# Reordering the opening stage of an eight-core streaming encoder step: high halves, squares, weight splits and identity products

## The chip, the cores and the metric

The kernel runs on the eight cores of one Trainium2 chip. Every core works on its own 128 of the 1024 prompt frames and nothing is exchanged between cores, so all eight run the same program on different data. The metric is the device time of one execution in microseconds (us), which is that of the slowest core; lower is better.

## The reference

One step of a two-layer encoder is computed, in fp32. Layer 0 is a Conformer convolution module followed by a SwiGLU feed-forward, layer 1 is windowed attention followed by a second feed-forward. The change touches the start of layer 0, cut here to its core:

```python
def rms_norm(x, g):
    y = x * rsqrt(mean(x * x, axis=-1, keepdims=True) + 1e-6)
    return y * g

def conv_glu_in(h, w_pw1, b_pw1):          # h: frames x 1024, w_pw1: 1024 x 2048
    a, gate = split(h @ w_pw1 + b_pw1, 2)
    return a * sigmoid(gate)

# layer 0
h = rms_norm(x, g_mix[0])
g = conv_glu_in(h, w_pw1, b_pw1)           # the input of the depthwise convolution
c = depthwise_conv31(pad(g, 30)) + b_dw    # causal, one filter of 31 taps per channel
x = x + silu(layer_norm(c)) @ w_pw2 + b_pw2
x = x + swiglu_ffn(rms_norm(x, g_ffn[0]))
# layer 1: attention with per-head norm, distance penalty and sinks, then a second feed-forward
```

## The kernel before, in words

**Layout.** Channels lie on the 128 partitions, in eight groups (`KD = 8`); frames lie along the free dimension. A core holds its 128 frames and those before them that it needs: 286 columns (`NE`) in the opening stage, later 256. Weights come as 176 tiles of 128 x 1024 fp32 (512 KB each) in the fixed order of `TAGS`: for each group c of the convolution first the tile of the gate ("g", c), then that of the linear half ("a", c), so that ("g", 0), ("a", 0), ("g", 1), ... are weights 0, 1, 2, ...

**Split products.** A value is split into a rounded high half and the rest, the low half; a product is high x high + high x low + low x high, thus 24 matmuls for a tile. ScalarE makes the high half of a weight (`hi(n)`, line 665) and VectorE the low half (`low(n)`, line 882); both go into a ring of five (`SPLIT`, `AHEAD`), and the raw tiles into another ring of five (`RAW`). The load of weight n on SyncE's queue (line 630) waits until `low(n - 5)` is done, since it overwrites that raw tile.

**Opening stage.** x comes in four pairs of groups (`x_in`, lines 632 and 635). ScalarE's `norm(0, ...)` (lines 667 to 680) takes the pairs in turn: it waits for the pair, writes two high halves (line 673), then one square of the whole pair (line 677); after the first pair it also does `hi(0)`. Then come `hi(1)` to `hi(4)`, then `factors(0)` (lines 681 to 687, logarithm and exponential, which give the factor 1/rms as `rs`), a table load (line 701) and the loop over c. VectorE makes the low halves of x (line 887) and the low halves of weights 0 to 4. GpSimd adds the four squares in two additions (`squares(0)`, line 1202) and leaves the last to TensorE (`STRAIGHT`). TensorE spins 14 products of identities (line 465), does tile ("g", 0) (`proj` with `fresh`, lines 336 to 355: eight products with the high half of x, each waiting for its own group, eight with the low half of the weight, eight with the low half of x), then `mean(0)` (lines 409 to 420: products of the sums with a matrix of ones, four in fp32), then ("a", 0), ("g", 1), ("a", 1).

**The loop over the groups c.** VectorE scales the gate out of PSUM (line 892), ScalarE takes the sigmoid (line 705), GpSimd multiplies by a mask (line 1212), VectorE scales the linear half (line 892), multiplies (line 944) and adds the carried state (line 947). Then 16 shifted copies of 32 partitions each are made for the depthwise convolution: eight on VectorE (`spread`, line 913), five on ScalarE (line 713), three on GpSimd (line 1220). With them and the filter tile `dw` TensorE does `taps(c)` (line 477, 64 products). TensorE's order is ("g", c), ("a", c), taps(c - 1): the copies of group 0 are first wanted after ("a", 1). In this loop ScalarE does `hi` of two weights per group after the sigmoid, and VectorE the two `low`, one ahead of the linear half and one ahead of `spread`.

Each engine works through its own list in order and waits on semaphores; nothing plans at run time.

Of the kernel before, what the change touches and what calls it, by code (L numbers as in the profile page):

```python
# [13 lines left out]
KD = D // P  # L14
# [16 lines left out]
NE = PAD + NT  # L31
# [5 lines left out]
N_OF = (NE, NT, NK, NQ)  # L37


STRAIGHT = (0, 3)  # L40


def sums_done(e):

    return sum(2 if i in STRAIGHT else 3 for i in range(e + 1))

# [10 lines left out]


BLOCKS = D // P


def ffn_order(l):
# [63 lines left out]
def build(nc):  # L128
# [18 lines left out]
    with ExitStack() as ctx:  # L147
# [177 lines left out]
        def _(pe):  # L325
# [10 lines left out]
            def proj(tag, c0, n, hi, lo, fresh=None):  # L336

                m = N_AT[tag]
                b = take(tag)
                o = ps[:, b, 0:n]  # L340
                wh, wl = whi[wslot(m)], wlo[wslot(m)]
                cols = [slice(P * k, P * (k + 1)) for k in range(KD)]
                pe.wait_ge(w_hi, m + 1)
                for k in range(KD):
                    if fresh:
                        pe.wait_ge(fresh[0], fresh[2] + k + 1)
                    product(o, wh, cols[k], hi[:, k, c0:c0 + n], start=(k == 0))
                    if not fresh:
                        product(o, wh, cols[k], lo[:, k, c0:c0 + n])
                pe.wait_ge(w_lo, m + 1)  # L350
                for k in range(KD):
                    ins = product(o, wl, cols[k], hi[:, k, c0:c0 + n], stop=(not fresh and k == KD - 1))
                if fresh:
                    for k in range(KD):
                        pe.wait_ge(fresh[1], fresh[2] + k + 1)
                        ins = product(o, wh, cols[k], lo[:, k, c0:c0 + n], stop=(k == KD - 1))
                ins.then_inc(t_full, 1)
# [50 lines left out]
            def mean(e):  # L408

                b = take(("mean", e))  # L410
                w = N_OF[e]
                pe.wait_ge(ss_ready, sums_done(e))
                for z in range(2):
                    ins = nc.tensor.matmul(ps[:, b, 0:w], ones_d[:], ssum[:, z, 0:w], start=(z == 0), stop=(z == 1 and e not in STRAIGHT))  # L414
                if e in STRAIGHT:
                    pe.wait_ge(sq_ready, 4 * (e + 1))
                    for z in range(2):
                        ins = nc.tensor.matmul(ps[:, b, 0:w], ones_d[:], sq[:, 3, z, 0:w], start=False, stop=(z == 1))
                ins.then_inc(t_full, 1)

            def norm(e, tag, c0, n):
# [203 lines left out]
        def _(sp):  # L625
# [12 lines left out]
            for n in range(2, NW):  # L638
                if TAGS[n] == ("G", 0, 0):

                    sp.wait_ge(st_copied, KD)
                    sp.dma_start(conv_d, st[:]).then_inc(out_done, 16)
                load(n)
                if n in (3, 6):
                    k = n // 3 - 1
                    sp.dma_start(dw[k][:].rearrange("p g u m -> p (g u m)"), dw_d[k]).then_inc(dw_in[k], 16)
                c = (n - 2 * AHEAD + 1) // 2
                if n == 2 * c + 2 * AHEAD - 1 and 2 <= c < KD:
                    full(sp, ("cv", c - 2))
                    sp.dma_start(dw[c % 2][:].rearrange("p g u m -> p (g u m)"), dw_d[c]).then_inc(dw_in[c % 2], 16)  # L650
# [7 lines left out]
        def _(act):  # L658
# [35 lines left out]
            nc.scalar.preload_act_table_set("natural_log_exp_and_others")  # L694
            act.wait_ge(consts, 8)
            act.wait_ge(small_in, 16)
            norm(0, lambda j: act.wait_ge(x_in[j], 16), lambda j: hi(0) if j == 0 else None)
            for n in range(1, AHEAD):
                hi(n)
            factors(0)  # L700
            nc.scalar.preload_act_table_set("sigmoid_and_others")
# [1 line left out]
            for c in range(KD):  # L703
                freed(act, ("g", c))
                nc.scalar.activation(sg[c % 2][:], sg[c % 2][:], ACT.Sigmoid, bias=col(C_B1 + KD + c)).then_inc(sig_ready, 1)
                hi(N_AT["g", c] + AHEAD)
                hi(N_AT["a", c] + AHEAD)
                if c >= 2:
                    full(act, ("cv", c - 2))
                act.wait_ge(gx_whole, c + 1)  # L710
                for g, z in BY_ACT:
                    dst, src = shifted(c, g, z)
                    nc.scalar.activation(dst, src, ACT.Copy).then_inc(xs_act, 1)  # L713
                if c == 3:
                    act.wait_ge(c0_moved, 1)
                    center_sq(0)
# [160 lines left out]
        def _(dve):  # L877
# [18 lines left out]
            for k in range(KD):  # L896
                x_low(0, k)
                if k == 1:
                    low(0)
            for n in range(1, AHEAD):  # L900
                low(n)
            dve.wait_ge(rest_in, 16)
            nc.vector.tensor_scalar(nsink[:], small[:, C_SINK:C_SINK + NH + 4], -1.0, None, ALU.mult).then_inc(neg_ready, 1)
# [28 lines left out]
            for c in range(KD):  # L932
# [2 lines left out]
                    shift()  # L935
                if c >= 2:
                    merge(c - 2)
                low(N_AT["g", c] + AHEAD)
                if c:
                    dve.wait_ge(gx_ready, c)  # L940
                times_rs(ta[:], ("a", c), NE)
                dve.wait_ge(sig_masked, c + 1)
# [3 lines left out]
                dve.wait_ge(gx_ready, c + 1)  # L946
                nc.vector.tensor_tensor(gx[:, c, S0:S0 + PAD], gx[:, c, S0:S0 + PAD],  # L947
                                        small[:, C_ST + PAD * c:C_ST + PAD * (c + 1)], ALU.add).then_inc(gx_whole, 1)
                if c == KD - 1:
                    spread(c)  # L950
                    merge(KD - 2)
                low(N_AT["a", c] + AHEAD)
                if c < KD - 1:
                    spread(c)
            merge(KD - 1)
            def minus_mean(k):
# [222 lines left out]
        def _(pool):  # L1179
# [12 lines left out]
            def squares(e):  # L1192

                n = N_OF[e]
                if e:
                    full(pool, ("mean", e - 1))
                for j in range(1, 3 if e in STRAIGHT else 4):
                    pool.wait_ge(sq_ready, 4 * e + j + 1)
                    if j > 1:
                        pool.wait_ge(ss_ready, (sums_done(e - 1) if e else 0) + j - 1)  # L1200
# [146 lines left out]
```

## Time and profile before

| | |
|---|---|
| runs shown | 554.52, 556.48 and 624.1 us; median 556.48 us |
| the profiled execution | 554.13 us, of which the slowest core's span, first to last instruction, 552.2 us (core 2) |
| spans of the eight cores | 543.8 to 552.2 us |
| busy, share of core 2's span | TensorE 96%, VectorE 74%, ScalarE 56%, GpSimd 9% |
| memory traffic | 102.74 MB, mean 186 GB/s |

The three runs are whole executions; the profile below is of one other execution, on its slowest core. Busy shares are averages over stages with different limits, and the wait that ends last in a stage is what sets it. The granted clock of TensorE is given as a share of its upper level of 2.4 GHz: 1.00 is that level and 0.50 is the lower one, 1.2 GHz. A mean between them means that a stretch holds some of both.

### The profile page before, as it was taken

What the parts mean: (1) busy time and instruction counts of PE and PEld (TensorE: products, weight loads), DVE (VectorE), ACT (ScalarE), POOL (GpSimd) and SP (SyncE); (2) the same over time, 40 slices, a digit from 0 to 9 for tenths busy, and PEclk for the clock granted to TensorE, in tenths of its full rate; (3) what the DMA queues carried; (4) which work ended last, traced back from release to release, by engine and by line L of the source; (5) the groups of instructions that cost most, each with busy time, mean ns of one, the idle gap of its engine ahead of it and who ended that gap; (6) DMA issues with size and microseconds to landing.
All of it is one profiled execution on the core that took longest, in us unless ns stands there. A gap on an engine that the chain in (4) does not pass through costs nothing.

```text
span 552.2 us, 10990 instructions; the slowest of 8 cores (543.8 to 552.2 us)
## 1 busy us (share of the span) xinstructions
PE 532.1 (96%) x4446; PEld 509.8 (92%) x4446; DVE 408.8 (74%) x729; ACT 312.0 (56%) x520; POOL 48.5 (9%) x80
## 2 busy tenths in 40 slices
PE   6989999798999999999999999978999999999998
PEld 6968887698999999999999999967999999999997
DVE  4677878669776777777555557996878999998662
ACT  6654545685644445445344457886447666666450
POOL 3132534203000000000001110000010000000000
PEclk8889999999999999999999999998999999999999
DMA  8945543306876656666665586300864888878870
GB/s 224 335 157 165 169 163 116 96 13 216 238 238 192 184 177 190 187 192 188 188 183 177 183 292 198 100 1 1 251 207 158 271 287 255 251 261 244 259 220 18
DMA packets 29889, 102.74 MB, mean 186 GB/s; under 512 B 3440, under 2 KB 5488, under 8 KB 29696
## 3 DMA queue, kind: packets, MB, share of 16 engines
q1 hardware_dynamic: 28512, 98.77, 57.5%
q10 hardware_dynamic: 1328, 3.29, 1.9%
q8 instruction: 35, 0.57, 0.4%
q14 instruction: 14, 0.11, 0.1%
HBM read 100.81 MB, written 1.46 MB: 185 GB/s over the span
## 4 chain that ended last, share of the span: by engine, by line
PE 89%; DVE 6%; ACT 2%; DMA 1%; issue 1%; SPq 0%; DVEq 0%; ACTq 0%
PE ps L334 78%; PE ps L477 5%; PE ps L465 2%; DMA x<-x_d 1%; DVE wlo L882 1%; DVE xs L913 1%; DVE sco L1121 1%; PE ps L414 1%; DVE ptl L1136 1%; PE ps L551 1%; PE ps L597 0%; ACT xhl L673 0%; ACT pth L840 0%; DVE sco L1131 0%; PE ps L577 0%
## 5 line engine op out<-in xcount | busy, mean ns | idle before, releaser
L882 DVE TENSOR_TENSOR wlo<-raw,whi 128x1024 fp32r<-128x1024 f32 x176 | 216.8, 1235 | 78.5 <-ACT whi L665 77.9
L665 ACT ACTIVATE whi<-raw 128x1024 fp32r<-128x1024 f32 x176 | 185.1, 1055 | 133.8 <-PE ps L334 126.0
L334 PE MATMUL ps<-xhl,whi 128*128 128x256 f32 (+3 forms) x1440 | 250.9, 307 | 3.6 <-ACT xhl L673 2.3
L334 PEld LDWEIGHTS ps<-xhl,whi 128*128 128x128 f32 x1440 | 209.7, 190 | 8.6 <-ACT xhl L673 3.8
L334 PE MATMUL ps<-xhl,wlo 128*128 128x160 f32 (+3 forms) x928 | 173.5, 266 | 0.0
L334 PEld LDWEIGHTS ps<-xhl,wlo 128*128 128x128 f32 x928 | 147.5, 192 | 0.0
L334 PE MATMUL ps<-hid,whi 128*128 128x256 f32 (+1 forms) x528 | 108.1, 303 | 0.0
L334 PE MATMUL ps<-hid,wlo 128*128 128x256 f32 (+1 forms) x352 | 91.7, 260 | 0.0
L334 PEld LDWEIGHTS ps<-hid,whi 128*128 128x128 f32 x528 | 87.1, 189 | 0.0
L334 PEld LDWEIGHTS ps<-hid,wlo 128*128 128x128 f32 x352 | 66.8, 190 | 0.0
L477 PE MATMUL ps<-xs,dw 128*32 128x256 f32 (+1 forms) x512 | 31.0, 396 | 3.6 <-DVE xs L913 3.6
L477 PEld LDWEIGHTS ps<-xs,dw 128*32 128x32 f32 (+1 forms) x512 | 17.2, 114 | 15.2 <-issue 6.7
L1202 POOL TENSOR_TENSOR ssum<-sq 128x572 f32<-128x572 f32 (+3 forms) x4 | 5.3, 1330 | 264.4 <-ACT sq L778 156.5
L913 DVE COPY xs<-gx 32x284 f32<-32x284 f32 x64 | 26.9, 420 | 1.9
L892 DVE TENSOR_TENSOR t<-ps,rs 128x256 f32<-128x256 f32 x44 | 18.7, 424 | 11.2 <-PE ps L334 9.0
L465 PE MATMUL ps<-ident 128*128 128x128 f32 x130 | 18.9, 308 | 4.8 <-DVE mn L1121 2.5
L465 PEld LDWEIGHTS ps<-ident 128*128 128x128 f32 x130 | 17.8, 220 | 5.4 <-DVE mn L1121 3.0
L1026 DVE TENSOR_REDUCE t<-ps 128x160 f32<-128x320 f32 x44 | 21.3, 484 | 0.6 <-PE ps L334 0.6
L713 ACT ACTIVATE xs<-gx 32x284 f32<-32x284 f32 (+1 forms) x40 | 17.5, 437 | 6.0 <-DVE gx L947 5.2
L765 ACT ACTIVATE hid<-af 128x256 fp32r<-128x256 f32 (+1 forms) x44 | 16.3, 370 | 7.6 <-DVE af L1013 7.1
L1013 DVE TENSOR_TENSOR af<-sl,t 128x256 f32<-128x256 f32 (+1 forms) x44 | 16.5, 376 | 5.3 <-DVE t L892 0.5
L759 ACT ACTIVATE sl<-t 128x256 f32<-128x256 f32 (+1 forms) x44 | 16.0, 364 | 5.8 <-DVE t L1026 3.8
(158 smaller groups left out, 496.2 us busy)
## 6 DMA issues: line engine op xcount, KB each, us to landing
raw<-w_d SPq DMA_DIRECT2D x176, 512.0 KB, 4.6
dw<-dw_d SPq DMA_DIRECT2D x8, 512.0 KB, 5.1
bias<-bias_d ACTq DMA_DIRECT2D x1, 2048.0 KB, 10.1
x<-x_d SPq DMA_DIRECT2D x4, 286.0 KB, 7.3
y_d<-x SPq DMA_DIRECT2D x8, 80.0 KB, 3.7
sbias<-sbias_d ACTq DMA_DIRECT2D x1, 320.0 KB, 6.7
conv_d<-st SPq DMA_DIRECT2D x1, 240.0 KB, 2.2
small<-small_d SPq DMA_DIRECT2D x1, 209.0 KB, 10.1
```

The lines of the kernel that those rows point to most:

```text
L334: return nc.tensor.matmul(o, w[:, wc], src, start=start, stop=stop)
L465: nc.tensor.matmul(ps[:, 4, 0:P], ident[:], ident[:], start=True, stop=True)
L477: ins = nc.tensor.matmul(ps[Q * g:Q * (g + 1), b, 0:NT], dw[c % 2][r, g, u, :], xs[c % 2][r, g, SHIFTS * u:SHIFTS * u + NT], start=(u == 0 ...
L665: nc.scalar.activation(whi[wslot(n)][:], raw[n % RAW][:], ACT.Copy).then_inc(w_hi, 1)
L713: nc.scalar.activation(dst, src, ACT.Copy).then_inc(xs_act, 1)
L759: nc.scalar.activation(sl[ft % 2][:, 0:n], t1[ft % 2][:, 0:n], ACT.Silu).then_inc(sl_ready, 1)
L765: nc.scalar.activation(hid[l][:, ft, 0, :], af[ft % 2][:, 0:n], ACT.Copy).then_inc(ah_ready, 1)
L882: nc.vector.tensor_tensor(wlo[wslot(n)][:], raw[n % RAW][:], f(whi[wslot(n)][:]), ALU.subtract).then_inc(w_lo, 1)
L892: nc.vector.tensor_tensor(dst, ps[:, bank(key), 0:n], rs[:, c0:c0 + n], ALU.mult).then_inc(free(key), 1)
L913: nc.vector.tensor_copy(dst, src).then_inc(xs_dve, 1)
L1013: nc.vector.tensor_tensor(af[ft % 2][:, 0:n], sl[ft % 2][:, 0:n], t2[ft % 2][:, 0:n], ALU.mult).then_inc(a_ready, 1)
L1026: nc.vector.tensor_reduce(dst, both, mybir.AxisListType.X, ALU.add).then_inc(free(key), 1)
```

## The change

- ScalarE: the six high halves of the second to fourth pair of x come one after another, and the squares of these pairs follow them. `hi(4)` moves from ahead of `factors(0)` to behind the sigmoid of group 0. `hi(6)` moves behind ScalarE's five copies of group 0.
- VectorE: for group 0, `low(4)`, `low(5)` and `low(6)` all move behind `spread(0)`; before, `low(4)` stood ahead of the gate, `low(5)` ahead of the linear half and `low(6)` ahead of the copies.
- GpSimd and TensorE: for the first norm GpSimd adds one pair of squares (one addition in place of two), and `mean(0)` has six products instead of four. The other three norms keep their sums (`POOL_SUMS`; norm 3 had two additions and keeps them).
- TensorE: in tile ("g", 0) three identity products are put ahead of the product of group 2, and one each ahead of groups 4 and 6 (`FILL`).
- SyncE: the first filter tile is loaded after weight 4 (before: after weight 3), the second after weight 7 (before: after weight 6).

```diff
@@ -37,12 +37,12 @@
 N_OF = (NE, NT, NK, NQ)
 
 
-STRAIGHT = (0, 3)
+POOL_SUMS = (1, 3, 3, 2)
 
 
 def sums_done(e):
 
-    return sum(2 if i in STRAIGHT else 3 for i in range(e + 1))
+    return sum(POOL_SUMS[:e + 1])
 
 
 
@@ -59,6 +59,7 @@
 
 
 BLOCKS = D // P
+FILL = {2: 3, 4: 1, 6: 1}
 
 
 def ffn_order(l):
@@ -343,6 +344,8 @@
                 pe.wait_ge(w_hi, m + 1)
                 for k in range(KD):
                     if fresh:
+                        if tag == ("g", 0) and k in FILL:
+                            spin(FILL[k])
                         pe.wait_ge(fresh[0], fresh[2] + k + 1)
                     product(o, wh, cols[k], hi[:, k, c0:c0 + n], start=(k == 0))
                     if not fresh:
@@ -411,11 +414,11 @@
                 w = N_OF[e]
                 pe.wait_ge(ss_ready, sums_done(e))
                 for z in range(2):
-                    ins = nc.tensor.matmul(ps[:, b, 0:w], ones_d[:], ssum[:, z, 0:w], start=(z == 0), stop=(z == 1 and e not in STRAIGHT))
-                if e in STRAIGHT:
-                    pe.wait_ge(sq_ready, 4 * (e + 1))
+                    ins = nc.tensor.matmul(ps[:, b, 0:w], ones_d[:], ssum[:, z, 0:w], start=(z == 0), stop=(z == 1 and POOL_SUMS[e] == 3))
+                for j in range(1 + POOL_SUMS[e], 4):
+                    pe.wait_ge(sq_ready, 4 * e + j + 1)
                     for z in range(2):
-                        ins = nc.tensor.matmul(ps[:, b, 0:w], ones_d[:], sq[:, 3, z, 0:w], start=False, stop=(z == 1))
+                        ins = nc.tensor.matmul(ps[:, b, 0:w], ones_d[:], sq[:, j, z, 0:w], start=False, stop=(j == 3 and z == 1))
                 ins.then_inc(t_full, 1)
 
             def norm(e, tag, c0, n):
@@ -641,8 +644,8 @@
                     sp.wait_ge(st_copied, KD)
                     sp.dma_start(conv_d, st[:]).then_inc(out_done, 16)
                 load(n)
-                if n in (3, 6):
-                    k = n // 3 - 1
+                if n in (4, 7):
+                    k = (n - 4) // 3
                     sp.dma_start(dw[k][:].rearrange("p g u m -> p (g u m)"), dw_d[k]).then_inc(dw_in[k], 16)
                 c = (n - 2 * AHEAD + 1) // 2
                 if n == 2 * c + 2 * AHEAD - 1 and 2 <= c < KD:
@@ -694,8 +697,16 @@
             nc.scalar.preload_act_table_set("natural_log_exp_and_others")
             act.wait_ge(consts, 8)
             act.wait_ge(small_in, 16)
-            norm(0, lambda j: act.wait_ge(x_in[j], 16), lambda j: hi(0) if j == 0 else None)
-            for n in range(1, AHEAD):
+            for k in range(KD):
+                if k % 2 == 0:
+                    act.wait_ge(x_in[k // 2], 16)
+                nc.scalar.activation(xh[:, k, 0:NE], x_of(0, k), ACT.Copy, scale=col(C_G["mix0"] + k)).then_inc(xh_ready, 1)
+                if k == 1:
+                    nc.scalar.activation(sq[:, 0, :, 0:NE], x_pair(0, 0), ACT.Square).then_inc(sq_ready, 1)
+                    hi(0)
+            for j in range(1, 4):
+                nc.scalar.activation(sq[:, j, :, 0:NE], x_pair(0, j), ACT.Square).then_inc(sq_ready, 1)
+            for n in range(1, AHEAD - 1):
                 hi(n)
             factors(0)
             nc.scalar.preload_act_table_set("sigmoid_and_others")
@@ -703,14 +714,19 @@
             for c in range(KD):
                 freed(act, ("g", c))
                 nc.scalar.activation(sg[c % 2][:], sg[c % 2][:], ACT.Sigmoid, bias=col(C_B1 + KD + c)).then_inc(sig_ready, 1)
+                if c == 0:
+                    hi(AHEAD - 1)
                 hi(N_AT["g", c] + AHEAD)
-                hi(N_AT["a", c] + AHEAD)
+                if c:
+                    hi(N_AT["a", c] + AHEAD)
                 if c >= 2:
                     full(act, ("cv", c - 2))
                 act.wait_ge(gx_whole, c + 1)
                 for g, z in BY_ACT:
                     dst, src = shifted(c, g, z)
                     nc.scalar.activation(dst, src, ACT.Copy).then_inc(xs_act, 1)
+                if c == 0:
+                    hi(N_AT["a", c] + AHEAD)
                 if c == 3:
                     act.wait_ge(c0_moved, 1)
                     center_sq(0)
@@ -897,7 +913,7 @@
                 x_low(0, k)
                 if k == 1:
                     low(0)
-            for n in range(1, AHEAD):
+            for n in range(1, AHEAD - 1):
                 low(n)
             dve.wait_ge(rest_in, 16)
             nc.vector.tensor_scalar(nsink[:], small[:, C_SINK:C_SINK + NH + 4], -1.0, None, ALU.mult).then_inc(neg_ready, 1)
@@ -935,8 +951,8 @@
                     shift()
                 if c >= 2:
                     merge(c - 2)
-                low(N_AT["g", c] + AHEAD)
                 if c:
+                    low(N_AT["g", c] + AHEAD)
                     dve.wait_ge(gx_ready, c)
                 times_rs(ta[:], ("a", c), NE)
                 dve.wait_ge(sig_masked, c + 1)
@@ -946,11 +962,15 @@
                 dve.wait_ge(gx_ready, c + 1)
                 nc.vector.tensor_tensor(gx[:, c, S0:S0 + PAD], gx[:, c, S0:S0 + PAD],
                                         small[:, C_ST + PAD * c:C_ST + PAD * (c + 1)], ALU.add).then_inc(gx_whole, 1)
+                if c in (0, KD - 1):
+                    spread(c)
+                if c == 0:
+                    low(AHEAD - 1)
+                    low(N_AT["g", c] + AHEAD)
                 if c == KD - 1:
-                    spread(c)
                     merge(KD - 2)
                 low(N_AT["a", c] + AHEAD)
-                if c < KD - 1:
+                if 0 < c < KD - 1:
                     spread(c)
             merge(KD - 1)
             def minus_mean(k):
@@ -1194,7 +1214,7 @@
                 n = N_OF[e]
                 if e:
                     full(pool, ("mean", e - 1))
-                for j in range(1, 3 if e in STRAIGHT else 4):
+                for j in range(1, 1 + POOL_SUMS[e]):
                     pool.wait_ge(sq_ready, 4 * e + j + 1)
                     if j > 1:
                         pool.wait_ge(ss_ready, (sums_done(e - 1) if e else 0) + j - 1)
```

## Rows read from the trace of the kernel before

All rows are of core 2, the slowest, where they name no other. Lines of a timeline hold: start in us, length in us, engine, line, operation, output <- input, shape, count, and in brackets the idle time of the engine before it and what ended that.

**Rows 1.** The page's chain of work that ended last, share of the span by engine.
```profile
PE 89%; DVE 6%; ACT 2%; DMA 1%; issue 1%; SPq 0%; DVEq 0%; ACTq 0%
```
**Rows 2.** Spans and granted clock by core.
```profile
core 5: 551.4 us, clock 0.991
```
**Rows 3.** Timeline of TensorE's matmuls, 0 to 48 us.
```profile
2.30 5.69 PE L465 MATMUL ps<-ident 128*128 128x128 f32 x28 [2.30 <-POOL ones_h L1190]
...
12.84 2.11 PE L334 MATMUL ps<-xhl,wlo 128*128 128x286 f32 x8
...
17.98 1.13 PE L418 MATMUL ps<-sq,ones_d 128*128 128x286 f32 x4
18.73 2.46 PE L334 MATMUL ps<-xhl,whi 128*128 128x286 f32 x16
...
27.30 1.21 PE L334 MATMUL ps<-xhl,wlo 128*128 128x286 f32 x8
31.00 5.33 PE L477 MATMUL ps<-xs,dw 128*32 128x256 f32 x64 [2.50 <-DVE xs L913]
...
42.73 3.66 PE L477 MATMUL ps<-xs,dw 128*32 128x256 f32 x64
```
**Rows 4.** Waits, 0 to 31 us: total, times, longest.
```profile
PE ps L334 <- ACT xhl L673: 1.8, 3, 0.9
```
**Rows 5.** Stretches: length; busy us (count) of PE, PEld, DVE, ACT, POOL; granted clock; DMA; GB/s.
```profile
10.50:17.20 6.70, 6.22 (x22) 5.48 (x23) 5.99 (x6) 5.27 (x9) 2.62 (x2) 0.50 1.00 317
...
31.00:34.30 3.30, 3.29 (x32) 1.88 (x36) 1.75 (x3) 2.43 (x3) 0.47 (x1) 0.50 0.17 68
```
**Rows 6.** Timeline of ScalarE, 0 to 48 us.
```profile
8.59 0.96 ACT L673 ACTIVATE xhl<-x,small 128x286 fp32r<-128x286 f32 x2 [0.85 <-DMA x<-x_d]
9.46 0.67 ACT L677 ACTIVATE sq<-x 128x572 f32<-128x572 f32 x1
...
16.40 1.06 ACT L665 ACTIVATE whi<-raw 128x1024 fp32r<-128x1024 f32 x1 [0.23 <-DMA raw<-w_d]
19.41 1.06 ACT L665 ACTIVATE whi<-raw 128x1024 fp32r<-128x1024 f32 x1 [1.96 <-DMA raw<-w_d]
20.38 0.48 ACT L684 ACTIVATE rs<-ps,eps 128x286 f32<-128x286 f32 x1
...
22.65 0.54 ACT L705 ACTIVATE sg<-sg,small 128x286 f32<-128x286 f32 x1
```
**Rows 7.** Timeline of VectorE, 0 to 48 us.
```profile
10.58 3.86 DVE L887 SCALAR_TENSOR_TENSOR xhl<-x,small,xhl 128x286 fp32r<-128x286 f32 x4 [0.47 <-ACT xhl L673]
...
25.86 0.52 DVE L944 SCALAR_TENSOR_TENSOR gx<-ta,small,sg 128x286 f32<-128x286 f32 x1
...
26.52 1.22 DVE L882 TENSOR_TENSOR wlo<-raw,whi 128x1024 fp32r<-128x1024 f32 x1
27.65 3.14 DVE L913 COPY xs<-gx 32x284 f32<-32x284 f32 x8
...
36.32 3.13 DVE L913 COPY xs<-gx 32x284 f32<-32x284 f32 x8
```
**Rows 8.** The tile x, 0 to 36 us: its later loads with their first and last issue, and all its landings.
```profile
L635 SPq DMA_DIRECT2D x<-x_d x3: 424/432/440, 1.7 to 2.6; - x3
...
DMA to landing us min/median/max: 3.5/7.3/8.2
```
**Rows 9.** The raw weight tiles, 0 to 36 us: from issue to landing.
```profile
DMA to landing us min/median/max: 4.0/9.0/12.7
```
**Rows 10.** Timeline of GpSimd, 0 to 45 us.
```profile
10.28 1.41 POOL L1202 TENSOR_TENSOR ssum<-sq 128x572 f32<-128x572 f32 x1 [8.03 <-ACT sq L677]
...
23.35 0.47 POOL L1212 TENSOR_TENSOR sg<-sg,small 128x158 f32<-128x158 f32 x1 [10.09 <-ACT sg L705]
```
**Rows 11.** Timeline of group 7 of the convolution, 88 to 110 us.
```profile
95.05 3.02 DVE L913 COPY xs<-gx 32x284 f32<-32x284 f32 x8
95.08 1.51 POOL L1220 COPY xs<-gx 32x284 f32<-32x284 f32 x3 [3.07 <-DVE gx L947]
```

## The prediction, made before the changed kernel was timed

> **What bounds the kernel now.** I read the chain of waits first, for the engine that sets the end: TensorE holds 89% of it [rows 1], so time is won where TensorE idles or runs at its lower clock. The cores come next: the slowest span is 552.2 us, and core 5 follows at 551.4 [rows 2], so a gain that core 2 alone has counts for 0.8 us at most. The remaining views are of the opening of core 2, where three losses are to be seen.
>
> First, TensorE's timeline: the 64 products of taps(0) start at 31.00 after 2.50 us of idling, released by a VectorE copy, though tile ("a", 1) ended at 28.51 (27.30 + 1.21) [rows 3]. Second, the clock: 0.50 from 10.5 to 17.2 and again from 31.0 to 34.3 [rows 5]. The first fall came among three waits for high halves of x, 1.8 us together [rows 4], the second during taps(0), right after the 2.50 us. Taps(0) took 5.33 us, taps(1) at the full level 3.66 [rows 3]. Third, ScalarE's timeline shows why VectorE was late: `hi(4)` waited 1.96 us for its raw tile and started at 19.41; the rms factor came behind it at 20.38 and the sigmoid at 22.65 [rows 6]. On VectorE one weight split more stood ahead of the copies, 1.22 us at 26.52 [rows 7].
>
> Everything later on TensorE follows taps(1), which started at 42.73 [rows 3] without a wait. So I work out when taps(1) starts afterwards; the rest shifts by as much, if nothing later is tied to an absolute time.
>
> **The change part by part.**
>
> *High halves ahead of squares.* The last pair of x landed by 10.8 (issue 2.6, longest landing 8.2 [rows 8]). With no square between, its two copies (0.96 a pair [rows 6]) end at 11.75. The squares (0.67 each) follow to 13.75, `hi(1)` ends at 14.8; ("a", 0) wants it at 16.8, its low half 2 us later: covered. If that cover were gone, the 1.06 of `hi(1)` would be on the path. `hi(2)` and `hi(3)` wait for their raw tiles as before, the latter starting at 16.40 [rows 6].
>
> *Identities between products.* 14 of them, 28 records, took 5.69 us [rows 3], 0.41 each, so five take 2.0 at most; 1.8 us of waits lay there [rows 4]. I take 0 to 0.4 on the path, and 0.15 as the value, as most of it fits: the eight high products end at 11.9.
>
> *The clock.* No row shows whether five identities keep it up. Between 7.8 and 17.2 us everything else is the same, and the bounds are the two levels: eight products with 2.11 us of busy time at the lower level against 1.21 at the upper [rows 3]. I take the upper, since the stream that lost the clock was one with gaps of up to 0.9 us [rows 4], and identities now lie in these. The remaining 16 products then take 2.1 and end at 14.0. At the lower level they would end at about 15.7.
>
> *One GpSimd sum, six products in the mean.* A sum takes 1.41 [rows 10]. The one left starts after the second square at 12.4 and is done at 13.95; the second sum and its wait are gone. Two fp32 products more cost between 0.75 (17.98 to 18.73) and 1.13 [rows 3]; I take 0.95, six make 2.9, and ("a", 0) starts at 16.8 where it was 18.73: 1.9 earlier. VectorE's last four low halves of x took 3.86 beside the two sums [rows 7]; now only one sum is left, starting when they are nearly done. They are wanted from 13.0 on: no cost.
>
> *Tiles ("a", 0), ("g", 1), ("a", 1)* took 18.73 to 28.51, 9.8 [rows 3], and now end at 26.6.
>
> *`hi(4)` behind the sigmoid.* `factors(0)` starts at 17.46 (16.40 + 1.06, `hi(3)`), the mean being ready at about 16.9. From there to the sigmoid 2.27 passed (20.38 to 22.65 [rows 6]): 19.75. The mask started 0.70 after it and took 0.47 [rows 6, 10]: 20.9. The linear half is out of PSUM by 20.6 (("a", 0) ends at 20.1). The product `gx`, at 25.86 before [rows 7], comes at 20.95.
>
> *Copies ahead of splits.* From `gx` to what followed the state addition 0.66 passed (25.86 to 26.52), and the eight copies took 3.14 [rows 7]: 21.6 to 24.75, where they ended at 30.79. ScalarE's copies stand behind `hi(4)` and `hi(5)` and end at about 24.6. Taps(0) is now released before TensorE comes to it: it starts at 26.6, without idling and so at the upper clock, and ends at 30.2 instead of 36.33.
>
> *What is late next.* Three splits of 1.22 (3.66) now stand behind the copies, ahead of group 1's gate. Before, from the end of group 0's copies (30.79) to the end of group 1's (39.45) 8.66 passed [rows 7]. So group 1's copies end at 24.75 + 3.66 + 8.66 = 37.05, and taps(1) starts 0.2 later, at 37.25; TensorE arrives at 36.6 (30.2 + 6.4, two tiles being 36.33 to 42.73) and idles 0.65. Taps(1) comes 5.5 earlier. For the weights the debt is covered: `low(5)` ends at 27.2 and ("g", 2) and ("a", 2) start from 30.2 on. The loads of weights 9 to 11 wait for these splits, thus start at 26.0 to 28.4 and land within 12.7 [rows 9], by 41.1; weight 9 is wanted at about 54. If that cover were gone, the split pair of 2.3 us would be on the path.
>
> *Filter tiles later in SyncE's queue.* The first takes the place of weight 4, which landed at 19.41 [rows 6]; wanted at 26.6, it costs nothing. The second stands one load later, behind `low(2)`, which ends near 17.5, and lands by 31 [rows 9], wanted at 37.25.
>
> *Sum.* Core 2 gains 5.5. Core 5 follows by 0.8 and its gain can be smaller, as far as 4.7 without being hidden by core 2; I take 5.0. The profiled execution's own time is 554.13, its span 552.2 and 1.9 around it: 549.1. The median of the runs shown is 556.48, one of them far off; the nearest lies 0.4 above the profiled one. I add 0.6: **549.7 us**.
>
> *A rule against it.* Now GpSimd's three copies meet VectorE's eight in full; before, a weight split lay beside the first of them. In group 7 the copies already follow the addition directly, and eight took 3.02 beside GpSimd's three in 1.51 [rows 11], not longer than the 3.14 of group 0 [rows 7]. The Trainium skill's page "SBUF — State Buffer", section "SBUF: two separate sides", says that VectorE and GpSimd share a port pair which one locks for a whole instruction while the other is blocked. The low halves beside the sums (3.86 for four) agree with it; the copies of group 7 do not. It is a rival below.
>
> **The rivals.**
>
> *The clock falls as before* (0.28). For it: identities fill 2.0 us at most, and the waits for landings stay. Then the 16 products end at 15.7, the clock returns at 17.2, and ("a", 0) starts at 19.3, 0.6 later than before. The sigmoid comes at 21.6, copies end at 26.9, taps(0) runs from 29.1 without a wait, and taps(1) starts at 39.4: a gain of 3.3, 551.4 us.
>
> *The new 0.65 us wait ahead of taps(1) brings the clock down there* (0.09), as 2.50 did ahead of taps(0): 1.7 is lost (5.33 - 3.66), 551.4. Against it: 0.65 is a quarter of 2.50.
>
> *VectorE's and GpSimd's copies block each other* (0.05): 1.5 on the eight copies [rows 11], which goes through the three splits to taps(1): a gain of 3.5, 551.2. Rows 11 speak against it.
>
> *Nothing arrives at the end* (0.05): the stage after is held by something with a fixed time, such as landings, and the run stays at about 554.2. Rows 3 show no wait ahead of taps(1), which speaks against it.
>
> *Slower* (0.03): TensorE stays at the lower level through the longer mean and the three tiles. Six mean products then take 5.8, three tiles about 6.0 each, taps(0) 5.33, ending at 44.8 instead of 36.33: about 563. It decides from the point where the lower level lasts 6.6 us beyond 17.2, as each such us costs half of one against the 3.3. That the clock came back at 17.2 amid the same stream [rows 5] speaks against it.
>
> **How the numbers follow.** The forecast has the remaining 0.50. Its own range is 548.6 (all 5.5 reach the end, at the profiled execution's level) to 552.3 (4.2 arrive, and the runs lie 2.35 above it, as the median does). Downwards the range goes to 546.5: a gain of 6.1 if TensorE alone sets taps(1), and one fall of the clock of 1.7 fewer somewhere later. Upwards it goes to 553.5: 3.3 gained, one such fall more and the 0.6. That holds the rivals but the last two. Over 2%, about what a measurement of this kernel can tell from no change, would be below 545.4 or above 567.6. Faster by that much 0.03, within 0.95, slower 0.02: nearly all cases are gains of about 1%.
>
> **What would show it.** Right: granted clock 1.00 from 10.5 to 17.2, `factors(0)` straight after `hi(3)` near 17.5, the sigmoid near 19.8, no idling ahead of taps(0) at about 26.6, 3.66 us for it, and taps(1) near 37.3 after a short wait for VectorE. Wrong: clock 0.50 there and taps(1) after 39; VectorE's eight copies of group 0 above 4 us; a wait of ("g", 2) for a weight split; or taps(1) early and the last instruction not.

## The result, and the profile after

The changed kernel took 550.88 us, the median of six runs, against 556.14 us of the kernel before in the same series; the ratio of the comparable runs is 0.9893, with a 95% interval of 0.9855 to 0.993. It is faster by about 1%, clear of the uncertainty and below 2%. The profiled execution took 550.64 us with a slowest span of 548.7 us, again on core 2, so the profiled pair differs by 3.5 us. In some executions, two of these six (567.55 and 576.03 us) and most of those on chip D below, some cores ran at a lower clock; they are left out of the ratios, and of the three chip-D traces in which it set in, at about 109 us, I read only the opening.

The page of the changed kernel: the chain by engine, which answers to [rows 1].

```profile
PE 88%; DVE 5%; DMA 4%; ACT 2%; issue 1%; SPq 0%; DVEq 0%
```

Granted clock of core 2 in the opening (columns as in [rows 5]; the third number from the end is the clock).

```profile
10.50:17.20 6.70, 6.64 (x39) 5.61 (x38) 3.73 (x7) 5.06 (x9) 1.43 (x1) 1.00 1.02 322
...
27.30:31.00 3.70, 3.70 (x65) 2.47 (x66) 1.95 (x3) 2.04 (x3) 0.47 (x1) 1.00 0.88 242
```

Both stretches that ran at 0.50 in [rows 5] are at 1.00. TensorE's timeline of the opening, lines that answer to [rows 3], and its wait for high halves, which answers to [rows 4]:

```profile
9.58 0.83 PE L335 MATMUL ps<-xhl,whi 128*128 128x286 f32 x2 [0.50 <-ACT xhl L703]
...
12.98 1.22 PE L335 MATMUL ps<-xhl,whi 128*128 128x286 f32 x8
...
15.00 2.09 PE L421 MATMUL ps<-sq,ones_d 128*128 128x286 f32 x8
16.71 2.52 PE L335 MATMUL ps<-xhl,whi 128*128 128x286 f32 x16
...
25.35 1.21 PE L335 MATMUL ps<-xhl,wlo 128*128 128x286 f32 x8
27.29 3.66 PE L480 MATMUL ps<-xs,dw 128*32 128x256 f32 x64 [0.73 <-ACT xs L727]
...
38.12 3.66 PE L480 MATMUL ps<-xs,dw 128*32 128x256 f32 x64 [0.71 <-issue]
```

```profile
PE ps L335 <- ACT xhl L703: 0.5, 1, 0.5
```

The waits for high halves shrank from 1.8 to 0.5 us, tile ("a", 0) starts at 16.71 (18.73 before), taps(0) at 27.29 (31.00) and at full speed, taps(1) at 38.12 (42.73). But taps(0) waits 0.73 us for copies of ScalarE, and taps(1) 0.71 us, for which the profile names no releaser ("issue"). Why, is seen on ScalarE and VectorE, lines that answer to [rows 6] and [rows 7]:

```profile
17.02 1.06 ACT L668 ACTIVATE whi<-raw 128x1024 fp32r<-128x1024 f32 x1 [0.65 <-DMA raw<-w_d]
...
20.26 0.54 ACT L716 ACTIVATE sg<-sg,small 128x286 f32<-128x286 f32 x1
20.71 1.04 ACT L668 ACTIVATE whi<-raw 128x1024 fp32r<-128x1024 f32 x1
23.65 1.06 ACT L668 ACTIVATE whi<-raw 128x1024 fp32r<-128x1024 f32 x1 [1.90 <-DMA raw<-w_d]
24.74 2.29 ACT L727 ACTIVATE xs<-gx 32x284 f32<-32x284 f32 x5
```

```profile
22.25 3.02 DVE L929 COPY xs<-gx 32x284 f32<-32x284 f32 x8
25.30 2.36 DVE L898 TENSOR_TENSOR wlo<-raw,whi 128x1024 fp32r<-128x1024 f32 x2
28.15 1.23 DVE L898 TENSOR_TENSOR wlo<-raw,whi 128x1024 fp32r<-128x1024 f32 x1 [0.49 <-ACT whi L668]
29.29 0.45 DVE L908 TENSOR_TENSOR sg<-ps,rs 128x286 f32<-128x286 f32 x1
...
34.78 3.13 DVE L929 COPY xs<-gx 32x284 f32<-32x284 f32 x8
```

`hi(5)` (at 23.65) waited 1.90 us for weight 5 and held ScalarE's five copies back until 27.03. VectorE's copies of group 0 were done at 25.27, but the gate of group 1 came only at 29.29, behind three splits, and group 1's copies ended at 37.91, while TensorE was ready for them at 37.4. On each of the eight cores taps(1) starts 0.21 to 0.22 us after these copies end, as taps(0) did on core 2 of the kernel before (30.79 and 31.00): they release it, and not the second filter tile, which now stands later in the queue.

**A yardstick.** Runs of this kernel differ by 1 us and more, so I compare openings: the starts of taps(0), taps(1) and taps(7), each read from TensorE's timeline of every core and averaged over the eight. "Clock fell" counts cores with a granted clock below 0.99 between 8 and 20 us. The ratio is to the kernel before, on the same chip; runs under one of the letters B, C and D shared a chip. Openings on different chips are compared only where nothing nearer exists, and the three of the changed kernel, 37.03 to 37.85 at taps(1), show how far that carries. "Opening only" stands where no ratio is given.

| kernel | chip | taps(0) | taps(1) | taps(7) | clock fell | ratio, 95% interval |
|---|---|---|---|---|---|---|
| before | first series | 30.80 | 41.82 | 97.36 | 8 | 1 |
| changed | first series | 26.88 | 37.85 | 93.40 | 1 | 0.9893, 0.9855 to 0.993 |
| no identities | B | 27.77 | 38.24 | 93.78 | 7 | 0.9939, 0.9913 to 0.9966 |
| splits back | B | 29.67 | 41.41 | 96.95 | 0 | 0.9984, 0.9959 to 1.0009 |
| splits only | B | 27.25 | 37.73 | 93.28 | 7 | 0.9926, 0.9905 to 0.9947 |
| early gate | B | 26.30 | 36.36 | 91.91 | 0 | 0.9908, 0.9873 to 0.9942 |
| changed, again | C | 26.30 | 37.03 | 92.59 | 0 | 0.9912, 0.9881 to 0.9944 |
| early gate, plain | C | 27.92 | 37.98 | 93.52 | 8 | 0.9914, 0.9883 to 0.9945 |
| early gate, two sums | C | 26.95 | 37.02 | 92.59 | 1 | opening only |
| early gate, squares between | C | 27.40 | 37.46 | 93.01 | 1 | opening only |
| changed, third | D | 26.49 | 37.05 | 92.58 | 0 | opening only |
| splits only, again | D | 27.35 | 37.86 | 93.40 | 6 | 0.9926, 0.9882 to 0.9969 |
| early gate, again | D | 26.44 | 36.50 | 92.04 | 0 | opening only |
| identities only | D | 31.22 | 43.24 | 98.81 | 1 | opening only |

From taps(1) to taps(7) every kernel takes 55.5 to 55.6 us: what is won at taps(1) is still there at taps(7), and the ratios follow it within their intervals.

### The profile page after: what moved, and what is told of

The parts are those of the page before. It is cut to its first block, busy times and chain, and to the rows that moved or that the text cites. A ratio compares the mean times of both kernels' runs of the same rounds, so it can differ in the third digit from the quotient of the medians.

```text
span 548.7 us, 11016 instructions; the slowest of 8 cores (541.9 to 548.7 us)
## 1 busy us (share of the span) xinstructions
PE 531.4 (97%) x4460; PEld 511.0 (93%) x4460; DVE 406.5 (74%) x729; ACT 312.9 (57%) x520; POOL 46.9 (9%) x79
## 4 chain that ended last, share of the span: by engine, by line
PE 88%; DVE 5%; DMA 4%; ACT 2%; issue 1%; SPq 0%; DVEq 0%
PE ps L335 77%; PE ps L480 5%; DMA raw<-w_d 4%; PE ps L468 2%; DVE wlo L898 1%; PE ps L554 1%; DVE sco L1141 1%; DVE ptl L1156 1%; ACT whi L668 1%; PE ps L580 1%; DVE xs L929 1%; PE ps L600 0%; PE ps L417 0%; ACT pth L856 0%; DVE sco L1151 0%
## 5 line engine op out<-in xcount | busy, mean ns | idle before, releaser
L480 PE MATMUL ps<-xs,dw 128*32 128x256 f32 (+1 forms) x512 | 29.3, 380 | 2.6 <-DVE xs L929 1.1
L468 PE MATMUL ps<-ident 128*128 128x128 f32 x140 | 20.2, 303 | 4.3 <-POOL ones_h L1210 2.3
L468 PEld LDWEIGHTS ps<-ident 128*128 128x128 f32 x140 | 19.0, 215 | 4.7 <-POOL ones_h L1210 2.3
```

The lines of the kernel that those rows point to most:

```text
L468: nc.tensor.matmul(ps[:, 4, 0:P], ident[:], ident[:], start=True, stop=True)
L480: ins = nc.tensor.matmul(ps[Q * g:Q * (g + 1), b, 0:NT], dw[c % 2][r, g, u, :], xs[c % 2][r, g, SHIFTS * u:SHIFTS * u + NT], start=(u == 0 ...
```

## The experiments

**Which part carries the gain.** Theory S: the weight splits taken off the way to group 0's copies. Rival C: the clock that the identities keep up.

The changed kernel without identities:

```diff
-FILL = {2: 3, 4: 1, 6: 1}
+FILL = {}
```

> The changed kernel without the five identity products in the first tile; all other edits stay. Yardstick: start of taps(1), mean of the eight cores, 41.82 us before and 37.85 after the change. Theory S (the gain is that group 0's copies no longer stand behind the splits of weights 4 to 6): the clock falls at some time between 10 and 13 us on most cores, the first tiles lose 1.5 to 2.2 us, taps(0) starts without a wait at about 28.5 and taps(1) at 39.3 to 39.9 mean; the run is 1.5 to 2 us above the changed kernel. Rival C (most of the gain is the clock that the identities keep up): taps(1) at 40.8 or later, more than 3 of the 4.0 us gone. Third possibility: the clock stays up without identities, since the waits are shorter now; then taps(1) stays at 37.9 and the identities do nothing.

The clock fell on seven cores, yet taps(1) came at 38.24, 0.4 us later than in the first profile of the changed kernel (1.2 later than in its other two) and earlier than either theory said. Core 3, columns as in [rows 5], and the start of its rms factor on ScalarE:

```profile
7.80:11.00 3.20, 2.06 (x10) 1.19 (x9) 2.72 (x5) 2.12 (x5) 0.00 (x0) 1.00 1.01 297
11.00:15.00 4.00, 3.97 (x17) 3.62 (x18) 1.86 (x4) 3.41 (x7) 1.41 (x1) 0.57 1.00 311
15.00:27.60 12.60, 12.60 (x88) 11.93 (x86) 9.21 (x18) 9.93 (x14) 2.36 (x6) 1.00 0.87 296
```
```profile
18.40 0.50 ACT L687 ACTIVATE rs<-ps,eps 128x286 f32<-128x286 f32 x1 [0.81 <-PE ps L421]
```

The lower level lasted some 3.4 us here (0.57 over 4.00 us), and on six of the seven cores; it was 6.7 on core 4, as on core 2 before [rows 5]. What TensorE loses there does not vanish later: the factor waits 0.81 us for TensorE's mean, so VectorE's chain is late with TensorE, and the wait ahead of taps(1) is 0.34 or 0.35 us on all eight cores, whether the clock fell or not. Rival C falls, and S holds for the place of the gain; it put the loss in the first tiles a little too high, as ("a", 0) starts at 18.06 on the mean of the cores, 1.3 and 1.5 us later than in the two kernels of chip B with identities (16.80 and 16.54).

The changed kernel with the splits in their old places:

On ScalarE and on VectorE, the first loop runs one weight further, and the splits and group 0's copies return to where the kernel before has them:

```diff
-            for n in range(1, AHEAD - 1):
+            for n in range(1, AHEAD):
...
-                if c == 0:
-                    hi(AHEAD - 1)
...
+                low(N_AT["g", c] + AHEAD)
...
-                if c in (0, KD - 1):
-                    spread(c)
-                if c == 0:
-                    low(AHEAD - 1)
-                    low(N_AT["g", c] + AHEAD)
...
-                if 0 < c < KD - 1:
+                if c < KD - 1:
```

> The changed kernel with only the weight splits put back: ScalarE's hi(4) ahead of the rms factor and hi(6) ahead of its copies, VectorE's low(4), low(5), low(6) where they were. Identities, high halves ahead of squares, single GpSimd sum and the order of the loads stay as changed. Theory S: TensorE ends tile (a, 1) at about 26.5 as in the changed kernel but idles 4 us or more ahead of taps(0), which starts at 30.5 to 31.5; taps(1) at 41.0 to 42.2 mean, so 0.8 us of gain at most is left, and the run is within 1 us of the kernel before. Rival C: taps(1) at 39 or earlier, most of the gain stays.

Only 0.4 us of gain is left at taps(1), and the run's interval holds 1. TensorE keeps its clock, ends the three tiles early and then stands still. On core 2:

```profile
29.58 5.35 PE L480 MATMUL ps<-xs,dw 128*32 128x256 f32 x64 [2.99 <-DVE xs L924]
```

Taps(0) took 5.35 us on all eight cores: the clock that was kept ahead of the wait was lost behind it. The wait was shorter than the 4 us I had expected, 2.51 to 3.63, and taps(0), at 29.67, earlier than 30.5.

The other way round, the kernel before with nothing but the moved splits (that diff reversed, on both engines), on two chips:

> The kernel before with only the moves of the weight splits on ScalarE and VectorE (hi(4), hi(6), low(4) to low(6)); no identities, squares between the high halves, two GpSimd sums, loads in the old order. Theory S: the clock falls as before near 10.5 to 12.5, tile (a, 1) ends at about 27.5 to 28.5, taps(0) follows without a wait and so at the full clock, taps(1) at 38.8 to 39.8 mean: 2 to 3 of the 4.0 us. Rival C: taps(1) at 40.8 or later.

> The kernel before with the moved weight splits alone, on the same chip as the changed kernel. If the splits carry the gain: taps(1) within 0.7 us of the changed kernel's mean, though the clock falls on six cores or more, and the two runs' ratios to the kernel before within 0.3%. If identities, high halves first and the single sum carry a part of their own: taps(1) 1 us or more later than the changed kernel.

Taps(1) at 37.73, and 37.86 on the other chip: about the 4.0 us by which the changed kernel led the kernel before in the first series (41.82 - 37.85), and 1.1 us ahead of the stretch expected the first time, though the clock fell on seven and on six cores. Beside it on chip D stands the changed kernel:

> The changed kernel, for a comparison on one chip with the two that follow, since the earlier ones were on different chips. Taps(1) at 36.9 to 37.9 us mean of the eight cores, with waits ahead of it of 0.3 us or more on most; no or one core with a fall of the clock before 20 us.

With 37.05 it is 0.8 us ahead of the splits alone, between the two marks I had set (0.7 and 1). Against the 41.82 of the kernel before in the first series the splits carry 3.96 of 4.77 us, and everything else 0.81; the kernel before was not traced on chip D with them, so the 3.96 is across chips and the 0.81 on one. Whether the two ratios lie within 0.3% of each other stays open, as the changed kernel gave none on chip D.

The kernel before with identities alone:

```diff
+FILL = {2: 3, 4: 1, 6: 1}
...
+                        if tag == ("g", 0) and k in FILL:
+                            spin(FILL[k])
```

> The kernel before with the five identity products in the first tile alone. Theory: the clock stays up to about 28 us on six cores or more and tile (a, 1) ends 0.8 us earlier or more, but group 0's copies still end near 30.5, so TensorE idles longer ahead of taps(0), which starts at 30.0 to 31.2, and taps(1) at 41.0 to 42.3: no gain. Rival C (the clock is the gain): taps(1) at 40 or earlier.

No gain; taps(1) came at 43.24, later than expected. Core 2:

```profile
24.64 1.21 PE L335 MATMUL ps<-xhl,wlo 128*128 128x286 f32 x8
31.22 5.06 PE L480 MATMUL ps<-xs,dw 128*32 128x256 f32 x64 [5.37 <-DVE xs L916]
```

The three tiles ended at 25.85 instead of 28.51, and all of it went into the wait, 5.37 us where it was 2.50; then taps(0) ran at the lower level for a part of its time on every core.

**What is late next.** Two more moves on the changed kernel, against the two waits that its profile shows: on ScalarE `hi(5)` goes behind the copies of group 0, on VectorE the gate of group 1 ahead of the splits.

```diff
-                hi(N_AT["g", c] + AHEAD)
-                if c:
+                else:
+                    hi(N_AT["g", c] + AHEAD)
...
                 if c == 0:
+                    hi(N_AT["g", c] + AHEAD)
...
+                if c != 1:
+                    times_rs(sg[c % 2][:], ("g", c), NE)
...
                 if c == 0:
+                    times_rs(sg[1][:], ("g", 1), NE)
                     low(AHEAD - 1)
```

> The changed kernel with two more moves: ScalarE does hi(5) after its five copies of group 0 (it waited there for the landing of weight 5 in the changed kernel), and VectorE scales the gate of group 1 directly after its copies of group 0, ahead of the splits of weights 4 to 6. Theory S (what is late next is VectorE's chain of group 1 behind the three splits): the wait ahead of taps(0) on core 2 (0.73 us) and those ahead of taps(1) (0.33 to 1.85 us) are gone, TensorE alone sets taps(1), which starts at 36.5 to 37.2 mean, 0.7 to 1.3 us ahead of the changed kernel, and the run is as much shorter. Rival: the end is set later by something with a fixed time; then taps(1) is earlier and the run is not.

Core 2 of this kernel, taps(0) and taps(1):

```profile
26.24 3.66 PE L480 MATMUL ps<-xs,dw 128*32 128x256 f32 x64
36.30 3.66 PE L480 MATMUL ps<-xs,dw 128*32 128x256 f32 x64
```

Neither waits, on any core, and the eight cores' taps(1) lie within 0.2 us. At 36.36 it is just ahead of the expected stretch and 0.7 to 1.5 us ahead of the changed kernel's three openings. The two moves were run together, so nothing parts them by experiment; in the first profile of the changed kernel core 2 alone waited ahead of taps(0), and all eight ahead of taps(1). The early gate's median was 548.07 us against 554.62 of the kernel before on that chip; whether the run is shorter than the changed kernel's, the intervals don't resolve. On one chip with it the opening stands alike:

> The early-gate kernel on the same chip. Taps(1) at 36.2 to 36.6 mean, all cores within 0.4 us of one another, 0.6 to 1.4 us ahead of the changed kernel; the run 0.5 to 1.5 us shorter than the changed one, which its interval may not resolve.

Taps(1) at 36.50 against 37.05 is 0.55 ahead; the cores lie between 36.08 and 36.81, a wider spread than on chip B and than the 0.4 expected.

> The changed kernel itself once more, to stand beside the others on one chip. Taps(1) at 37.5 to 38.2 us mean of the eight cores with waits ahead of it on most, taps(0) at 26.7 to 27.1, and the run 4.5 to 6 us shorter than the kernel before.

This repetition of the changed kernel gave a ratio of 0.9912 (0.9893 in the first series); its taps(1) was at 37.03, just ahead of the expected stretch. No core waited ahead of taps(0), which started at 26.30, but that is not the reason, as one core alone had waited there in the first profile. `factors(0)`, with which VectorE's chain begins, started 0.76 us earlier on the mean of the cores (17.41 against 18.17): weight 3, which `hi(3)` ahead of it reads, had landed earlier on most cores, and the clock fell on none. So the wait of taps(0) behind `hi(5)` is not there in every run, while the one for group 1's gate is.

**What the other edits are worth once TensorE alone sets taps(1).** The early-gate order without them, on the kernel before, is the diff of the splits-only kernel with the gate and `hi(5)` moved as above:

> The kernel before with the moved weight splits and the two moves of the run with the early gate (hi(5) behind ScalarE's copies, gate of group 1 ahead of the splits), but without identities, with the squares between the high halves, two GpSimd sums and the old order of loads. In the early-gate run TensorE alone sets taps(1) (36.36 mean, taps(0) 26.30). Theory S': with VectorE's chain out of the way, what TensorE loses in the first tile reaches taps(1) whole: the clock falls on most cores, taps(0) at 27.0 to 27.6 and taps(1) 10.06 later, at 37.1 to 37.7, the run 0.8 to 1.3 us above the early-gate run. Rival: the remaining edits (identities, high halves first, one sum) are worth nothing together; taps(1) at 36.4.

Taps(0) at 27.92 and taps(1) at 37.98, both just past the expected stretches, and taps(1) 1.5 to 1.6 us after the early gate's 36.50 and 36.36 (on other chips), the clock fallen on all eight cores. That is about twice the 0.8 that the other edits made on chip D in the changed order, but not because TensorE alone sets taps(1): the difference is there already at ("a", 0), which starts at 18.21 here and at 16.55 in the changed kernel on this chip, where on chip D it is 17.65 for the splits alone and 16.72. The lower level lasted 6.7 us on three cores and 3.4 on five here, against two and four there. In either order nearly all of what TensorE loses ahead of ("a", 0) reaches taps(1). In the whole run 0.9914 and the early gate's 0.9908 are not resolved.

The early gate with two GpSimd sums in place of one:

```diff
-POOL_SUMS = (1, 3, 3, 2)
+POOL_SUMS = (2, 3, 3, 2)
```

> The early-gate kernel with two GpSimd sums for the first norm, so four products in the mean instead of six. Theory: the second sum ends at about 15.4 us, TensorE waits for it from 14.05, 1.3 us, and saves 0.95 for two products: taps(0) and taps(1) 0.2 to 0.5 later than 26.30 and 36.36. Rival: the second sum is hidden, and the two products saved make taps(1) 0.5 to 1 earlier.

```profile
15.20 1.23 PE L417 MATMUL ps<-ssum,ones_d 128*128 128x286 f32 x4 [1.21 <-POOL ssum L1225]
```

On core 2 TensorE waits 1.21 us for the second sum; two products saved give 0.86 back (2.68 us for six on core 2 of the early gate, 1.82 for four here). Mean taps(1) is 0.66 later than the early gate's 36.36, more than the expected 0.2 to 0.5; without core 0, whose clock fell and which came at 38.20, it is 0.49, and the chips differ.

The early gate with the squares between the high halves:

```diff
+                if k % 2 == 1:
+                    nc.scalar.activation(sq[:, k // 2, :, 0:NE], x_pair(0, k // 2), ACT.Square).then_inc(sq_ready, 1)
...
-                    nc.scalar.activation(sq[:, 0, :, 0:NE], x_pair(0, 0), ACT.Square).then_inc(sq_ready, 1)
-            for j in range(1, 4):
-                nc.scalar.activation(sq[:, j, :, 0:NE], x_pair(0, j), ACT.Square).then_inc(sq_ready, 1)
```

> The early-gate kernel with the square of each pair of x again between the high halves, as in the kernel before. Theory: the last high half comes 0.6 us later, so taps(0) and taps(1) come 0.5 to 0.8 later than 26.30 and 36.36 on cores that keep the clock, and the longer waits may let the clock fall on some, which costs these 0.9 to 1.9 more. Rival: the landing of x hides it and nothing changes.

Taps(1) is 1.10 later than 36.36, beyond the expected 0.5 to 0.8, and the clock fell on one core. Waiting for landings doesn't hide this order.

Each of these two runs undoes one edit, and each loses. What the two edits do together is seen at the start of ("a", 0). None of the moved splits lies ahead of it, so the traces of one chip can be compared there whatever the order of the splits (mean of the eight cores):

| edits of the opening, apart from the splits | chip B | chip C | chip D |
|---|---|---|---|
| none | 17.55 | 18.21 | 17.65 |
| identities alone | | | 16.59 |
| all but the identities | 18.06 | | |
| all but the single sum | | 17.25 | |
| all but the high halves first | | 17.65 | |
| all | 16.54, 16.80 | 16.55 | 16.67, 16.72 |

The identities alone reach what all the edits reach. With the squares between the high halves, the second sum is done before TensorE wants it, and the mean needs four products only. Core 2 with identities alone:

```profile
14.18 1.13 PE L417 MATMUL ps<-ssum,ones_d 128*128 128x286 f32 x4
15.14 1.13 PE L421 MATMUL ps<-sq,ones_d 128*128 128x286 f32 x4
15.89 2.46 PE L335 MATMUL ps<-xhl,whi 128*128 128x286 f32 x16
```

The mean takes 1.71 us there, without a wait, and 2.67 in the changed kernel. On chip D the last high half of x ends at 12.29 with identities alone and at 11.66 in the changed kernel. So high halves first wins 0.6 and the two products more that it asks for cost 0.96: the pair of edits is worth nothing measurable there. The kernel with the moved splits and the identities alone was not run.

## Why the prediction was right, and where it was not

The sign, the range and the place were right: 550.88 us in 546.5 to 553.5, won ahead of taps(1) and kept to the end. By its steps, on core 2:

- *High halves first, identities, the mean:* ("a", 0) was forecast at 16.8 and started at 16.71. Six products took 2.67 (14.04 to 16.71), forecast 2.9. But "the second sum and its wait are gone" counts a wait that the kernel before did not have: its mean followed the last product of the tile without idling on every core. The gain over 18.73 is the clock's, as the table of ("a", 0) shows.
- *The clock* stayed up on seven of eight cores, as forecast. **Its price was mis-sized:** I set 2.2 us between the forecast and the rival in which it falls (taps(1) at 37.25 or 39.4), from the 6.7 us that core 2 of the kernel before spent at the lower level. That was one of the longer cases: five of its eight cores spent 3.4, and so did six of the seven that fell without identities. All edits but the splits, the clock among them, made 0.8 on one chip, and leaving out identities cost 0.4 to 1.2 at taps(1), across chips. Where the fall lasted 6.7, the price holds: without identities core 4 started ("a", 0) 7.6 us after its last high half of x and core 0, which kept the clock, 5.1; the 2.5 between them is what I had between 16.8 and 19.3.
- *`factors(0)` behind `hi(3)`:* `hi(3)` started at 17.02 instead of 16.40, as weight 3 landed later; sigmoid 20.26, forecast 19.75, and the copies of VectorE ended at 25.27, forecast 24.75, all by the same half us.
- **The step that failed** is "ScalarE's copies stand behind `hi(4)` and `hi(5)` and end at about 24.6": they ended at 27.03. I added up the two splits and did not ask when weight 5 lands. Its landing took longer than any in [rows 9]:

```profile
DMA to landing us min/median/max: 14.5/14.5/14.5
```

- *What is late next* was named rightly, VectorE's three splits ahead of group 1's gate, and the early-gate run shows it. From the end of group 0's copies to that of group 1's 12.6 us passed (25.27 to 37.91), forecast 12.3: `low(6)` waited 0.49 for `hi(6)`, again behind the late `hi(5)`. The wait ahead of taps(1) brought no clock down, another rival: it was 0.33 to 1.85 us on the eight cores, and taps(1) took 3.66 on all of them.
- *The sum:* 5.5 us on core 2 at taps(1) was 4.6 (42.73 to 38.12). The 5.0 set for the run was 3.5 in the profiled pair, and the interval of the ratio, 3.9 to 8.1 us of 556.14, holds it; the repetition's 0.9912 is 4.9 us. (By their own terms the bounds of the range come to 546.3 and 553.1, not 546.5 and 553.5; nothing hangs on it.) Core 2 lost a further 1.1 between taps(7) and the end. Its attention stage had the lower clock for longer, 0.91 against 0.95 over 37 us (changed kernel first, then before):

```profile
346.00:383.00 37.00, 31.52 (x228) 28.58 (x227) 30.31 (x106) 28.23 (x84) 0.00 (x0) 0.91 0.05 15
```
```profile
349.00:386.00 37.00, 31.04 (x234) 27.83 (x232) 31.14 (x113) 28.74 (x87) 0.00 (x0) 0.95 0.06 18
```

That fits the size, but nothing was run to test it.

- *The shared port pair:* the copies did not block each other. The eight copies took 3.02 beside GpSimd's three, as in group 7 [rows 11]:

```profile
22.28 1.51 POOL L1240 COPY xs<-gx 32x284 f32<-32x284 f32 x3 [0.84 <-DVE gx L963]
```

The low halves of x behave otherwise: the six of the later pairs, which end before the one GpSimd sum starts at 12.39, now take 2.65 together, where the last four took 3.86 beside two sums [rows 7]:

```profile
9.56 2.65 DVE L903 SCALAR_TENSOR_TENSOR xhl<-x,small,xhl 128x286 fp32r<-128x286 f32 x6 [0.48 <-ACT xhl L703]
```

This agrees with what the Trainium skill's page "SBUF — State Buffer", section "SBUF: two separate sides", says of VectorE instructions with two SBUF inputs beside a GpSimd instruction that reads SBUF. The same section says that an fp32 copy from SBUF to SBUF runs in a mode that locks GpSimd out; for these copies, 3.02 us and 1.51 side by side, the measurement decides against it.

## What to carry to other kernels

Ask what each engine's next consumer waits for, and put in front only that: moving three weight splits behind sixteen short copies gave 3.96 of the 4.77 us at taps(1), with no work saved. Then follow the debt to the next group and the landing of whatever the moved work reads; both took back a part here, and paying both gave another 0.6 to 1.5 us at taps(1). Work that only quickens an engine which then waits, such as identities that keep the clock up, is worth nothing until that wait is gone. And measure edits that lean on each other as a pair: high halves first and the single sum each seemed needed when one was taken back, while both together moved ("a", 0) by nothing measurable.

## What the runs showed of the hardware

Five identity products in the gaps of the first tile decide the clock there: it fell on 0 or 1 of the eight cores in the nine openings with them and on 6 to 8 in the five without. With nothing else altered it fell on 7 without them and on 0 or 1 in the changed kernel's three. The Trainium skill's page "TensorE: Matmul & The Clock Gate", section "Part 1: The HAM clock gate", says that the throttled state is the default and activity releases it. On core 2 of the kernel before the clock came back amid products that followed each other without a gap, between 17 and 18 us and between 34 and 35, which agrees with the second half; the first half no run here shows, as the granted clock reads 1.00 in the first 2 us of the span, with TensorE still idle. A tile that ended earlier ended in a longer wait and so lost the clock later, on every core, in taps(0): 5.06 to 6.55 us against 3.66 in the run with identities alone, 5.35 with the splits back. The length of the wait is not all that decides: in the kernel before core 2 lost the clock after 2.50 us, while core 0 waited 3.42 and took 3.66 for taps(0). Why it kept the clock stays open.

Unexpected was the spread of landings. On core 2 weight 5 was issued at 9.0 us before and 9.1 after, and landed at 20.7 and 23.6, 11.7 and 14.5 us later; over the eight cores of the changed kernel it took 12.4 to 14.5. The order of loads is not enough for a cause: in its repetition the changed kernel waited on no core ahead of taps(0). Nor did the splits-only kernel, which has the old order. No run put only the loads back, so why core 2's landing was late stays open.
